# Attention stages of a two-block transformer: heads in pairs, another order of the three attentions

**Profile.** One profiled execution on the slowest core, in us unless ns is written; L12 is line 12 of the kernel. 1 busy time (PEld: TensorE's weight loads), 2 busy tenths in 40 slices (PEclk: granted clock), 3 DMA queues, 4 the chain that ended last, 5 costly groups with the idle time before them and its releaser, 6 DMA issues.

```text
span 2812.9 us, 30025 instructions
## 1 busy us (share of the span) xinstructions
PE 2573.5 (91%) x12308; PEld 1920.5 (68%) x12308; DVE 1124.9 (40%) x1563; ACT 834.8 (30%) x1327; POOL 239.7 (9%) x225
## 2 busy tenths in 40 slices
PE   6999999999998999979999998777999969999996
PEld 4788888977776777768778877464778754444442
DVE  4657575433433323353344442535443451111113
ACT  5435445232322223232233343334432210000000
POOL 0213140311110000000000001322000000000000
PEclk9999999999999999989999999898999979999998
DMA  4112112132224232212222243110312269999994
GB/s 142 60 53 76 52 69 98 46 125 85 88 77 150 90 135 105 103 69 90 90 87 93 98 143 101 60 49 8 127 70 95 76 262 410 409 409 409 409 409 196
DMA packets 154639, 402.58 MB, mean 143 GB/s; under 512 B 7313, under 2 KB 25105, under 8 KB 154385
## 3 DMA queue, kind: packets, MB, share of 16 engines
q1 hardware_dynamic: 150032, 385.04, 36.7%
q0 software_dynamic: 4480, 15.73, 1.6%
HBM read 385.81 MB, written 14.94 MB: 142 GB/s over the span
## 4 chain that ended last, share of the span: by engine, by line
PE 81%; DVE 7%; DMA 5%; ACT 3%; issue 2%; POOL 1%; SPq 0%; DVEq 0%; POOLq 0%; ACTq 0%
PE banks L93 18%; PE banks L95 18%; PE banks L94 18%; PE banks L1817 4%; PE banks L1848 4%; DMA work<-w_down_in 2%; PE banks L1798 2%; PE banks L1875 2%; PE banks L1708 2%; PE banks L1368 2%; DMA ring<-w_down_in 2%; PE banks L1683 2%; PE banks L1372 1%; PE banks L1467 1%; PE banks L1361 1%
## 5 line engine op out<-in xcount | busy, mean ns | idle before, releaser
L93 PE MATMUL banks<-work_split,ring_split 128*128 128x512 f32 x1536 | 619.0, 403 | 43.0 <-DVE ring_split L87 26.1
L87 DVE TENSOR_TENSOR ring_split<-ring,ring_split 128x1024 fp32r<-128x1024 f32 (+1 forms) x296 | 359.9, 1233 | 721.5 <-ACT ring_split L82 721.5
L94 PE MATMUL banks<-work_split,ring_split 128*128 128x512 f32 x1536 | 604.1, 393 | 0.0
L95 PE MATMUL banks<-activations_T_split,ring_split 128*128 128x512 f32 x1184 | 466.8, 394 | 0.0
L82 ACT ACTIVATE ring_split<-ring 128x1024 fp32r<-128x1024 f32 (+1 forms) x296 | 302.6, 1041 | 321.0 <-PE banks L95 258.6
L93 PEld LDWEIGHTS banks<-work_split,ring_split 128*128 128x128 f32 x1536 | 292.8, 191 | 107.5 <-DVE ring_split L87 30.4
L94 PEld LDWEIGHTS banks<-work_split,ring_split 128*128 128x128 f32 x1536 | 293.0, 191 | 59.6 <-issue 1.0
L94 PE MATMUL banks<-ring_split,work_split 128*128 128x512 f32 (+1 forms) x736 | 286.7, 390 | 0.0
L95 PE MATMUL banks<-ring_split,work_split 128*128 128x512 f32 (+1 forms) x736 | 286.6, 389 | 0.0
L95 PEld LDWEIGHTS banks<-activations_T_split,ring_split 128*128 128x128 f32 x1184 | 225.1, 190 | 48.7
L93 PE MATMUL banks<-ring_split,work_split 128*128 128x512 f32 x384 | 153.4, 399 | 15.1 <-DVE ring_split L87 10.0
(11 more groups left out here) (290 smaller groups left out, 3225.6 us busy)
## 6 DMA issues: line engine op xcount, KB each, us to landing
ring<-w_gate_up_in SPq DMA_DIRECT2D x32, 2048.0 KB, 23.8
ring<-w_in_in SPq DMA_DIRECT2D x31, 2048.0 KB, 7.8
ring<-w_down_in SPq DMA_DIRECT2D x24, 2048.0 KB, 15.5
work<-w_gate_up_in SPq DMA_DIRECT2D x24, 2048.0 KB, 24.4
work<-w_down_in SPq DMA_DIRECT2D x12, 2048.0 KB, 18.9
ring<-w_in_in SPq DMA_DIRECT2D x17, 1024.0 KB, 7.7
ring<-w_up_in SPq DMA_DIRECT2D x8, 2048.0 KB, 8.3
activations_T<-w_gate_up_in SPq DMA_DIRECT2D x8, 2048.0 KB, 23.7
```

The costliest lines, as they stand in the source:

```text
L87: s.mark(dve.tensor_tensor(R(dst), src, R(hi).bitcast(F32), ALU.subtract), what)
L93: pe.matmul(out, R(ll), R(rh), start=start, stop=False)
L94: pe.matmul(out, R(lh), R(rh), start=False, stop=False)
L95: return pe.matmul(out, R(lh), R(rl), start=False, stop=stop)
```

**Starting point.**

| what | value |
|---|---|
| time, median of 3 runs | 2816.07 us (2815.06 to 2816.33) |
| profiled execution, own time / span | 2814.55 us / 2812.9 us |
| TensorE busy, granted clock over the span | 91%, 0.963 |
| VectorE, ScalarE, GpSimd busy | 40%, 30%, 9% |
| n on TensorE, first score to last values | 1750.1 to 1827.6 us |
| projection groups 22 to 29, then m | 1827.6 to 1892.8 us; m alone about 28 us |
| g on TensorE, first score to last values | 1922.0 to 2005.9 us |
| one unit of n once it flows (scores at 1799.73, 1801.16, 1802.81) | about 1.5 us |
| one unit of m, without its waits (0.52 + 0.27 + 0.52) | about 1.3 us |
| one projection product of 512 columns (three matmuls) | 0.68 us |
| stretch 1750 to 1780: TensorE busy, clock | 21.2 of 30 us, 0.77 |
| stretch 1780 to 1810 | 23.0 of 30 us, 0.89 |
| stretch 1870 to 1900 | 19.2 of 30 us, 0.92 |
| stretch 1900 to 1930 | 13.3 of 30 us, 0.63 |
| stretch 1960 to 1990 | 28.6 of 30 us, 1.00 |
| stretch 2010 to 2050 (merge) | 40.0 of 40 us, 1.00 |

**Computes.**

```python
z = einsum('bsd,df->bsf', x, w_in)
q_na, k_na, v_na, q_g, k_g, v_g, q_m, gate_logits = split(z)
# n: neighbourhood, 8 heads of 64; 8 rows x 16 of 64 columns, in 4 blocks of 128 queries x 256 keys, with bias
s = einsum('rcqhd,rckwhd->hrcqkw', qg, k_blk) / 8;  p = softmax(where(in_win, s + bias, -1e30))
y_na = einsum('hrcqkw,rckwhd->rcqhd', p, v_blk)
# g: 8 query heads on 2 key heads of 64, 512 x 512, after rms_norm and rope of q and k
q, k = apply_rope(rms_norm(q_g)), apply_rope(rms_norm(k_g));  y_gqa = softmax(q @ k.T / 8) @ v_g
# m: memory, 4 heads of 128, 512 queries x 256 keys
mk, mv = split(mem @ w_mem_kv);  y_mem = softmax(q_m @ mk.T / sqrt(128)) @ mv
merged = sum_g sigmoid(gate_logits_g + b_gate_g) * (y_g @ w_branch_g)       # g = n, g, m
x = layer_norm(ALPHA * x + merged @ w_out);  x = layer_norm(ALPHA * x + experts(x))
```

**Modification.**

- A unit becomes a pair of heads (for m, two blocks of 128 queries of one head). For n and g the two score products each contract over 64 partitions, one head on partitions 0 to 63, the other on 64 to 127, into two different banks; the zeroed copies of the queries and GpSimd's staging are gone. The values products of the two heads alternate, each into 64 of the 128 output rows.
- VectorE takes one maximum, one reciprocal and one division for both heads; ScalarE still takes an exponential for each and one copy of the transposes for both. The division is now a tensor by tensor multiplication with a broadcast factor.
- The order is m, then n and g as one run of 32 pairs without a break. Projection products are laid between the parts of each step (`step_fill`): 88 in m, 24 around the transposes before n, 32 in n (the last 32 are the gate groups of the merge's first part, which had stood behind g), none in g.
- The q and k of g are projected before those of n, so that norm and rope come behind m with three groups of projection beside them. The loops are unrolled; bias has two buffers; results of g are kept in SBUF.

```diff
-            project(range(1))
+            steps = project(range(34))            # one product each; groups 30 to 33 are the gates
+            def attend(fam):
+                for i in range(PAIRS2[fam] + 3):   # {"m": 8, "a": 32}; in "a", i < 16 is n, the rest g
+                    f = step_fill(fam, i)
+                    if i < PAIRS2[fam]:
+                        attn_scores(fam, i)
+                    fill(f[0])
+                    if 0 <= i - 2 < PAIRS2[fam]:
+                        attn_turn(fam, i - 2)
+                    fill(f[1])
+                    if i >= 3:
+                        attn_values(fam, i - 3)
+                    fill(f[2])
+            fill(KB)
             turn_d(2)
-            project(range(1, 3))
+            fill(2 * KB)
             turn_d(3)
-            project(range(3, 22))
-            attend("n")
-            project(range(22, 30))
+            fill(11 * KB)
             attend("m")
+            fill(3 * KB)
             for n in range(6):
...
                     mm = pe.transpose(psum[2 + n % 2][:, t * P:(t + 1) * P], src, ident)
                 r_pe.mark(mm, f"T{n}")
-            attend("g")
+                fill(1)
+            fill(2 * KB - 6)
+            attend("a")
+        def step_fill(fam, i):
+            if fam == "m":
+                return (3, 3, 2)
+            return {0: (3, 2, 0), 1: (3, 2, 0), 2: (2, 2, 0), 3: (1, 1, 0)}.get(i, ((1, 0, 1), (1, 0, 0), (1, 0, 0),
+                    (1, 0, 1), (1, 0, 0), (1, 0, 1))[i % 6] if i < 16 else (0, 0, 0))
+            def attn_scores(fam, i):
+                kind, B, u = attn_of(fam, i)
...
+                elif i >= 2:
+                    pe.wait_ge(*(at_vec[fam](f"s{i - 2}") if kind == "n" or i == 16 else at_act[fam](f"ex{i - 2}")))
+                to = scores_at(fam, i)             # a bank for each of the two heads (m: one for both)
+                for s in range(2):
...
+                    half = slice(64 * s, 64 * s + 64)
...
+                        mm = pe.matmul(to[:, s, :], qgT[half, B - 4, u * P:(u + 1) * P], kgT[half, (B - 4) // 2, :], start=True, stop=True)
+            def attn_turn(fam, i):
+                pe.wait_ge(*at_vec[fam](f"n{i}"))
+                if i >= (2 if fam == "m" else 1):
+                    pe.wait_ge(*at_act[fam](f"pT{i - 2 if fam == 'm' else i - 1}"))
...
+            def attn_values(fam, i):
+                pe.wait_ge(*at_act[fam](f"pT{i}"))
...
+                    for k in range(K):
+                        for s in range(2):
...
+                            mm = pe.matmul(o[64 * s:64 * s + 64, u * P:(u + 1) * P], lhsT, p[:, s, k * P:(k + 1) * P], start=(k == 0), stop=(k == K - 1))
+            def softmax_step(fam, i):              # VectorE
...
+                    vec.mark(dve.tensor_reduce(nmax[:, c:c + 2], src, AX, ALU.max, negate=True), f"max{i}")
+                m = i - 1
...
+                    dve.wait_ge(*at_act[fam](f"ex{m}"))
+                    vec.link(dve, dve.reciprocal(pinv[:, c:c + 2], psums[:, c:c + 2]))
+                    vec.mark(dve.tensor_tensor(p, p, pinv[:, c:c + 2].unsqueeze(2).broadcast_to([P, 2, nk]), ALU.mult), f"n{m}")
+            def softmax_step(fam, i):              # ScalarE
...
+                    for s in range(2):
+                        a = act.activation(probs_at(fam, i)[:, s, :], src[:, s, :], ACT.Exp, bias=nmax[:, c + s:c + s + 1], accum_out=psums[:, c + s:c + s + 1])
+                    at_act[fam].mark(a, f"ex{i}")
+                m = i - 2
...
+                    at_act[fam].mark(act.activation(turned_sb(fam, m), turned_at(fam, m), ACT.Copy), f"pT{m}")
```

More of the change, by code:

```diff
@@ L28 @@
 PAIRS = A_HEADS // 2
-TURNS = (("ring", 4 * 4096), ("activations_T", 4096), ("work", 26500))
+TURNS = (("ring", 3 * 4096), ("halves", 4096), ("activations_T", 4096), ("work", 26500))
 FILL = dict(root=8, scores=6, turn=6, inverse=4, level=(3, 3), w=4, state=(2, 2), out=16)
@@ L192, in build @@
[L192 to L197, removed]
+        A0, A1 = 12 * 512, 12 * 512 + 11264
@@ L476, in _ @@
                     n2_tab.mark(sp.dma_start(gain, T["gains"].rearrange("o (a n) -> o a n", a=2).broadcast_to([P, 2, 64])), "gain")
+                    for b in range(2):
+                        load_bias(b)
                 if n == 4:
@@ L479, in _ @@
                     v_st.mark(sp.dma_start(v_rows.rearrange("(t p) d -> p t d", p=P), vnN), "v")
[L480 to L493, removed]
@@ L495, in _ @@
-            WB2 = T["w_branch_2"].rearrange("(g k p) n -> g p k n", p=P, k=4)
[L497 to L518, removed]
@@ new lines, in _ @@
+            sp.wait_ge(*p_pe("g25"))
+            load_gate(0, 0)
+            sp.wait_ge(*r_pool("vg"))
+            sp.wait_ge(*r_pe("T5"))
+            sp.wait_ge(*v_st("v"))
+            for cb, start in enumerate((0, 8, 24, 32)):
+                for half in range(2):
+                    rows = v_rows.rearrange("(r c) d -> r c d", c=64)[4 * half:4 * half + 4, start:start + 32, :]
+                    v_ld.mark(sp.dma_start(vband[:, cb * 2 + half, :], rows), f"v{cb}{half}")
+            sp.wait_ge(*p_pe("g29"))
@@ new lines, in _ @@
+            load_gate(1, 0)
+            for b in range(2, 4):
+                load_bias(b)
+            sp.wait_ge(*p_pe("g33"))
+            load_branch(0, 0)
+            sp.wait_ge(*at_pe["a"]("AV15"))
+            sp.wait_ge(*y_sd["n"]("y3"))
+            y_ld["n"].mark(sp.dma_start(y_n, y_rows[0:4].rearrange("k p n -> p k n")), "y")
+            sp.wait_ge(*at_pe["a"]("AV31"))
+            load_branch(1, 0)
+            sp.wait_ge(*mg_w[2]("w0.0"))
+            load_branch(2, 0)
+            sp.wait_ge(*y_sd["m"]("y3"))
@@ L716, in _ @@
+            for b in range(2):
+                store_y("m", b)
+                square(b)
+            square(2)
+            store_y("m", 2)
+            square(3)
+            store_y("m", 3)
             for t in range(NT):
@@ L725, in _ @@
             r_pool.mark(i, "dup")
-            for n in range(4):
-                i = pool.tensor_copy(vdup[:, :, n * 64:(n + 1) * 64], qkN[:, :, 640 + n // 2 * 64:704 + n // 2 * 64])
-            r_pool.mark(i, "vdup")
-            pool.wait_ge(*r_pool("vdup"))
-            staged("g")
+            for b in range(4):
+                store_y("n", b)
+                if b < 2:
+                    add_mask(b + 2)
         @block.scalar
@@ L1133, in _, with evacuate2 @@
                 split_mk(n)
-            for g in range(30):
-                if g == 22:
-                    attend("n")
+            def evacuate2(g):
                 act.wait_ge(*p_pe(f"g{g}"))
@@ L1163, in _ @@
+            for g in range(14):
+                evacuate2(g)
                 if 1 <= g < 5:
                     split_tile(p_act, t2_vec(f"AT{g - 1}1"), g - 1)
-            attend("m")
+            for i in range(11):
+                softmax_step("m", i)
+                for g in groups_ended("m", i - 1):
+                    evacuate2(g)
             act.wait_ge(*r_vec("ss"))
             r_act.mark(act.activation(gst, gst, ACT.Sqrt, bias=eps, scale=1.0 / 64), "root")
+            for g in range(24, 28):
+                evacuate2(g)
@@ new lines, in _ @@
+            for g in range(28, 30):
+                evacuate2(g)
+            for i in range(34):
+                softmax_step("a", i)
+                for g in groups_ended("a", i - 1):
+                    evacuate2(g)
+                if 18 <= i < 22:
+                    split3(i - 14, 0)
+                if 22 <= i < 24:
+                    if i == 22:
+                        act.wait_ge(*y_ld["n"]("y"))
+                    split_y(i - 22)
+            def merge2(c):
+                for i in range(4 if c else 0):
+                    act.wait_ge(*mg_pe(("br21", "br23", "gate22", "gate23")[i] + ".0"))
+                    split3(i, c)
+                for g, b, part in events2:
+                    early = c == 0 and g == 0
+                    if part == "gate" and early:
+                        act.wait_ge(*p_act(f"e{30 + b}"))
+                    else:
+                        act.wait_ge(*mg_pe(f"{part}{g}{b}.{c}"))
@@ L1203, in merge2 @@
+                        mg_act.mark(act.activation(sg2[:, b, :], sg2[:, b, :] if early else psum[b][:, :], ACT.Sigmoid,
+                                                   bias=cols[:, V_BG + c * 4 + g * 8 + b:V_BG + c * 4 + g * 8 + b + 1]), f"sg{g}{b}.{c}")
                     i = piece_done(g, b, part)
-                    if i is not None and i + 4 < 18:
-                        split(i + 4)
-                    if only(c) and (b, part) == (1, "gate"):
+                    if i is not None and i + 4 < 18 and not (early and i < 4):
+                        split3(i + 4, c)
@@ L1207, in merge2 @@
+                    if c == 0 and g and (b, part) == (1, "gate"):
+                        act.wait_ge(*(at_vec["a"]("y7") if g == 1 else y_ld["m"]("y")))
                         for k in range(2 * g, 2 * g + 2):
```

(121 more changed lines are left out.)

495 lines of the change are left out of this document (240 added, 255 removed).

**Effect.** The kernel now needs 2.9% less time.

The changed kernel takes 2733.45 us (median of 4 runs, 2732.53 to 2734.1) against 2816.2 us: 82.7 us less, a ratio of 0.9707 with a 95% interval from 0.9693 to 0.9722. The profiled execution took 2733.19 us, its span 2731.4. TensorE is busy for 2517.1 instead of 2573.5 us, with a mean clock of 0.968 instead of 0.963.

The account below looks back on a forecast made before the run. TensorE was taken to bound the kernel, waiting only around the attentions. Savings of 44 (n with gates), 21 (m, rope, staging) and 16 (g) make 81, less 6 for splits and evacuations, 75 us: 2741 us, range 2718 to 2772.

Parts of the forecast that it names:

- What n waited for before: At each start of a pass of n: TensorE waits 4.85 us for the softmax chain.
- n with the gates: In n with the gates' products inside: 16 pairs of about 3.4 us take 55 us instead of 77.5 + 22, saving 44.
- Ahead of n: Before n: m and rope go from 28 us to 21 of work and perhaps 3 of waits; savings 4 + 17.
- Rope and staging: Before n: three projection groups (16.5 us) cover most of the 20.94 us rope wait, the 2.68 us staging wait goes; saving 17.
- m's work: In m, booked with rope: 28 us become 21 of work and perhaps 3 of waits, saving 4.
- groups 14 to 21: Projection groups the new order puts inside the compared stretch: 278 us before without them, 322 us with them.
- g: In g: a pair falls from 5.0 to 3.1 us of TensorE; 16 pairs and the drain take 68 us, saving 16.
- one transpose buffer ties copy and transposes: In g: a single transpose buffer ties a loop over two steps, 7.6 us, or 3.8 us a pair.
- all splits and evacuations: Deducted from the summed saving: 6 us for splits and evacuations that queue behind softmax work.
- The overlap: In g: 64-row scores overlap as matmuls of 64 columns do, so a pair falls from 5.0 to 3.1 us of TensorE.
- The sum: Whole kernel: savings 44 + 21 + 16 = 81, less 6, give 75 us.
- The slow alternative: 64-row scores don't overlap, TensorE idles, clock 0.63; pairs 5.5 us in n, 6.7 in g: 2825 us; chance of slower 0.03.

**Why the prediction was right, and which of its terms were off.**

**Outcome and cause.** The forecast was 2741 us (2718 to 2772); the change took 2733.45 us instead of 2816.2. The main cause is not that TensorE's matmuls of two heads overlap, nor the projection products between the steps of the attentions (the filler): with every matmul of n and g kept from overlapping and the filler run ahead of the attentions instead, the kernel still took 2760.6 us, 54 to 56 less than before. What is left there is the order of the stages, the missing staging by GpSimd, the passes run as one sequence, and softmax and TensorE steps for two units at a time. TensorE's timelines say where these 54 to 56 us lie: n took 50.3 us instead of 78.2, what stands ahead of n from projection group 14 on (gates included) 138.4 instead of 167.2, and g 86.8 instead of 83.9, so g gained nothing from them. The overlap is worth 16.1 us with the filler in place (2749.6 without overlap) and 9.2 us without it (2760.6 against 2751.4); the filler 17.9 us with the overlap and 11.0 us without. They fill partly the same gaps, so they are 27.1 us together and not 34.

**What n waited for before: wrong.** The prediction took the 4.85 us of idle TensorE at the start of a pass of n for the softmax chain starting up. The timeline names VectorE there, but VectorE was itself held by GpSimd, which had to add the mask to the bias. With that addition cut short in the kernel before, the wait fell to 1.84 us and the time by 12.2 us. So the larger part of the wait was the mask, and only the rest the chain's own start. VectorE and GpSimd in the kernel before (timelines), one pass earlier:

```profile
1772.93 0.42 DVE L2288 TENSOR_TENSOR ring<-banks,work 128x256 f32<-128x256 f32 x1 [3.60 <-POOL work L675]
```
```profile
1764.58 3.00 POOL L668 TENSOR_TENSOR work<-work,const 128x128 f32<-128x128 f32 x8 [21.40 <-PE banks L1683]
1769.48 3.42 POOL L675 TENSOR_TENSOR work<-work 128x1536 f32<-128x1536 f32 x1 [1.90 <-DMA work<-na_bias_in]
```

The queries and the bias had one buffer each, so the zeroed queries (3.00 us), the load of the bias and the mask (3.42 us) could start only when the scores of the pass before were done. The change has two buffers for the bias and no zeroed queries. The sum was not hurt, as n's whole duration was replaced whatever its waits were called.

**n with the gates: 4 us too good.** Forecast: 44 us saved, 16 pairs in 55 us. Measured: 40 us saved, in 61.9. Steady pairs came every 3.3 us, as forecast (3.4). The term left out is a transfer: the value bands of n are loaded only once the transposes of g's q and k have left their place (the load was issued at 1802.03, right behind the last of them), and the first values of n waited 5.62 us for them, with a granted clock of 0.52 in the 6 us behind.

**Ahead of n: 13 us too bad.** Forecast: 21 us saved, 4 by m and 17 by rope and staging. Measured: 34. Rope and staging together gave less than forecast, 14.4 us: the wait for rope fell from 20.9 to 9.2, and the 2.7 for GpSimd went. Rope's chain on VectorE still starts behind m, and the three groups of projection behind m cover only part of it (16 more products stand between and behind the transposes, not 24 in all). But m was booked with 24 us, 21 of work and 3 of waits, and cost 16.6: with its 88 products it took 66.2 us, of which the 56 products of 512 columns are 38.1 (0.68 each) and the 32 of 256 columns 11.5 (0.36 each), and TensorE waited for nothing in it. The mis-sized term is m's work, 16 units of 1.3 us: two units done together took less than two units one by one, 0.67, 0.35 and 0.81 us for scores, transposes and values (starts 1706.10 to 1706.77, 1715.40 to 1715.75, 1724.73 to 1725.54), so 1.8 us a pair instead of 2.6 (the first matmul of the product behind each takes a little longer, 0.32 to 0.42 us from start to start instead of 0.23, which is in the 16.6). And groups 14 to 21 had taken 49.0 us in the kernel before, where 43.5 were booked: 3.6 us of it was a wait for ScalarE to empty a bank, with a granted clock of 0.66 in the 5 us behind.

**g: right in kind, the splits in it sized too small.** Forecast: TensorE's work for a pair from 5.0 to 3.1 us, a pair every 3.8 because one transpose buffer ties copy and transposes, 68 us in all. Measured: 3.1 us of work, a pair every 3.48, 74.6 us in all, so 9 us saved instead of 16. The wait of 0.7 us in every second pair is for that copy, as forecast. The difference is six pairs in which ScalarE and VectorE also split weights and values for the merge: they took 34.4 us in place of 20.9, 13.5 us where 6 had been set aside for all splits and evacuations. TensorE's granted clock fell to 0.89 in part of this stretch. With the splits behind g the pairs took 3.48 us, the merge waited 6.56 us once, and the kernel took 2726.55 us, 6.9 less. The reason is the order of each engine's program: high half behind copy, low half behind high half, next maximum behind low half, next exponential behind maximum. What g did save came from the overlap: without it g took 86.8 us, more than the 83.9 before.

**The overlap: right, its worth not asked.** The 64-row scores do run side by side: a g pair's scores take 1.09 us, and 1.8 to 2.0 when they are given all 128 rows. The Trainium skill, "TensorEngine Tiling (Array Packing)", section Key Properties, says that tiles operate independently and can execute their matmuls in parallel. By that rule, the trace agrees. But the halved scores alone are worth 4.5 us (with an interval as wide), while TensorE is busy with scores for 29.9 us instead of 49.8: the loop through the softmax, 3.48 us a pair and 5.73 in the six slow ones, was already longer than TensorE's 3.1, and only what goes beyond it counts.

**The sum** is near (75 forecast, 82.7 measured) partly by luck, because misses cancel: 13 too little ahead of n, against 4 too much in n and 1.5 too much in g with its splits. The slow alternative had 2825 us with no overlap of scores and a clock of 0.63 (its own paces, 5.5 us a pair in n and 6.7 in g, add up to about 2813). It did not come near even where overlap was taken away: 2749.6 us, mean clock 0.968.

**What stays open.** Of the 54 to 56 us, the wait for GpSimd's mask is 12.2, by the kernel before with its mask cut short, and 10 to 12 are the shorter wait for rope, by the timelines. The rest was not separated by a run. The timelines put most of it in n and in m. In n TensorE waited 9.5 us instead of 20.3 and was busy for 40.8 us instead of 57.1, at a mean granted clock of 0.93 instead of 0.82; m, with its 2.4 us wait for GpSimd ahead, took 29.6 us before and 20.8 without overlap and filler. That the starts of four passes are paid once, that a pair costs TensorE less than two units, and that VectorE runs one instruction for two units all fit this; which of them counts for how much is not shown.

**What to carry to other kernels.**

Before counting a wait as the cost of the engine that the trace names, look at what that engine waited for: here it was a one-buffer load and a mask added by a third engine (3.42 us). When TensorE's work in a pipelined loop is halved, expect only the distance to the next loop (here 3.48 us against 3.1), and keep side work that goes through two engines in turn, such as splits, out of that loop. Filler and shorter matmuls fill the same gaps; add them up once.

**What the runs showed of the hardware.**

- Matmuls into different halves of the output rows overlap even when they do not alternate: eight values instructions of n take 0.59 us alternating and 0.60 us head by head, and 1.02 us when both heads use the same 64 rows. For sixteen in g it is 1.02, 1.51 and 1.89 us. So the order made no difference for runs of four instructions of a head, and took back half of the overlap for runs of eight.
- Behind a wait of TensorE the matmuls can run at a lower clock, but need not: of the four pairs of g in the kernel after whose transposes had waited 2.59 us, two took 1.94 us for them (at 1887.68 and 1904.88, granted clock 0.56 and 0.57, near the lower of the two levels, 1.2 GHz) and two 1.06 to 1.07 (at 1899.15 and 1916.35, granted clock 1.00, which is 2.4 GHz).
- Two units of m in one go cost TensorE less than two single ones: 2.20 us a pair (1757.21 to 1759.41, in the kernel with neither overlap nor filler) against two times 1.3 in the kernel before.
